# Around the memory output projection: two low halves move to GpSimd, all squares are added by VectorE, and the mean moves two products on

### What is the reference?

```python
def _rmsnorm(x, g):
    y = x * lax.rsqrt(jnp.mean(x * x, axis=-1, keepdims=True) + RMS_EPS)
    return y * g

h = h + mixed @ w_out
h = h + _memory_attention(_rmsnorm(h, g_mem_q), _rmsnorm(mem, g_mem_kv), w_q_mem, w_kv_mem, w_o_mem)
h = h + (silu(n @ w_ffn_gate) * (n @ w_ffn_up)) @ w_ffn_down      # n = _rmsnorm(h, g_ffn)
return _rmsnorm(h, g_final)
```

### What was edited?

In steps 0 to 2, ScalarE writes the two quarters A12 and A22 times their gain into a new float32 tile `normed`, and GpSimd subtracts the high halves from it (`lows`), where VectorE did so from `h`. GpSimd adds no squares any more: VectorE adds all sixteen after its last sum T4. ScalarE squares all sixteen after the projection, the first two before the group and the others, four at a time, behind the group's first three snapshots, the last two behind the fourth. The mean is taken after the seventh product of the first group instead of after the fifth. The waits are adapted.

```diff
--- before.py
+++ after.py
@@ -57,6 +57,7 @@
 
 LEFT = {"A11": 0, "S1": 1, "S2": 2, "S4": 3, "S3": 4, "A12": 5, "A22": 6}
 SPLIT_AS = tuple(LEFT)
+POOL_LO = ("A12", "A22")
 QUARTERS = ("A11", "A21", "A22", "A12")
 RIGHT = ("B11", "T1", "T2", "B22", "T3", "B21", "T4")
 SLOT = (0, 1, 2, 3, 0, 1, 2)
@@ -311,6 +312,8 @@
 
         _, cells_g, cells_u, cells_s = phase(
             ("pad_c", [P, 2 * T], F32), *[(f"cells_{n}", [P, 2, 2, HALF], F32R) for n in "gus"])
+
+        (_, normed) = phase(("pad_n", [P, 25 * T + HALF], F32), ("normed", [P, 3, 2, HALF], F32))
 
         def left(name, k):
 
@@ -387,7 +390,7 @@
             sem("ms_full"), sem("mx_ready"), sem("mp_exp"), sem("mr_ready"), sem("mp_ready"))
         mt_full, mt_hi, mt_lo, mav_full, om_hi, om_lo = (
             sem("mt_full"), sem("mt_hi"), sem("mt_lo"), sem("mav_full"), sem("om_hi"), sem("om_lo"))
-        n21_s, sum_s = sem("n21_s"), sem("sum_s")
+        n21_s, sum_s, nlo_pool, normed_s = sem("n21_s"), sem("sum_s"), sem("nlo_pool"), sem("normed_s")
         b11_in, f2_in, b21_in, t_made = sem("b11_in"), sem("f2_in"), sem("b21_in"), sem("t_made")
         prod, snapped, c_read = sem("prod"), sem("snapped"), sem("c_read")
         c22_made, tile1_made, silu_ready, gr_made = sem("c22_made"), sem("tile1_made"), sem("silu_ready"), sem("gr_made")
@@ -612,14 +615,22 @@
                 pool.wait_ge(summed, 2 * KT + q + 1)
                 pool.tensor_tensor(part, part, sq[:, blk(q % 2, HALF)], ALU.add).then_inc(summed, 1)
 
+            def lows(n):
+
+                for m, name in enumerate(POOL_LO):
+                    hi, lo = left(name, n)
+                    pool.wait_ge(normed_s, 2 * n + m + 1)
+                    pool.wait_ge(nhi_ready, 2 * KT + 7 * n + SPLIT_AS.index(name) + 1)
+                    pool.tensor_tensor(lo, normed[:, n, m, :], hi.bitcast(F32), ALU.subtract).then_inc(nlo_pool, 1)
+
             for b in range(2):
                 pool.wait_ge(w_rounded, W_FF - 1 + b)
                 for part in range(4):
                     at = blk(part, 2 * P)
                     ins = pool.tensor_tensor(w_lo[:, b, at], stage[:, b, at], w_hi[:, b, at].bitcast(F32), ALU.subtract)
                 ins.then_inc(w_split, 1)
-                for q in (range(3), range(3, 8))[b]:
-                    add_square(q)
+                for n in ((0,), (1, 2))[b]:
+                    lows(n)
 
             with pool.Fori(0, GROUPS) as g:
                 for pos, name in enumerate(RIGHT):
@@ -1094,14 +1105,16 @@
                     for p, w in enumerate((w_hi, w_hi, w_lo)):
                         for k in range(4):
                             if first and not up and k in (0, 3) and p < 2:
-                                made = 7 * k + SPLIT_AS.index(name) + 1 if k else 21
+                                made = (7, 5)[p] * k + SPLIT_AS.index(name) + 1 if k else (21, 15)[p]
                                 pe.wait_ge((nhi_ready, nlo_ready)[p], 2 * KT + made)
+                                if p and k == 0:
+                                    pe.wait_ge(nlo_pool, 6)
                             ins = pe.matmul(ps[:, bank, :], w[:, b, c + k * P:c + (k + 1) * P], left(name, k)[p == 1],
                                             start=(opening and p == 0 and k == 0), stop=(closing and p == 2 and k == 3), skip_group_check=True)
                             if p == 0 and k == 0:
                                 ins.then_inc(w_begun, 1)
                     ins.then_inc(prod, 1)
-                    if first and not up and pos == 4:
+                    if first and not up and pos == 6:
                         mean(4 * KT + 1)
 
             seven(0, False, True)
@@ -1634,11 +1647,10 @@
                 src, g = residual(n, 1)
                 act.wait_ge(bank_free, B_OM + 4 * n + 2)
                 act.activation(unrounded("S3", n), src, ACT.Copy, scale=g).then_inc(n21_s, 1)
-                if n == 1:
-                    square(0, 0)
-                    square(0, 1)
                 if n == 3:
                     right_hi(0, 0, True)
+                if n == 3:
+                    act.wait_ge(nlo_pool, 6)
                 left_hi(n, "S1")
                 if n == 0:
                     om_weights(0)
@@ -1647,14 +1659,11 @@
                 left_hi(n, "S2")
                 left_hi(n, "S4")
                 left_hi(n, "S3")
-                left_hi(n, "A12", 3)
-                left_hi(n, "A22", 2)
-                if n == 1:
-                    square(0, 2)
-                    square(0, 3)
-                if n == 2:
-                    for c in range(4):
-                        square(1, c)
+                for m, (name, c) in enumerate((("A12", 3), ("A22", 2))):
+                    left_hi(n, name, c)
+                    if n < 3:
+                        src, g = residual(n, c)
+                        act.activation(normed[:, n, m, :], src, ACT.Copy, scale=g).then_inc(normed_s, 1)
 
             def snapshot(g, up, which, pos, first=False):
 
@@ -1676,19 +1685,28 @@
                 snapshot(g, up, 0, 0, begun)
                 right_hi(g, 4)
                 if begun:
-                    square(2, 2)
-                    square(2, 3)
+                    square(0, 2)
+                    square(0, 3)
+                    square(1, 0)
+                    square(1, 1)
                 snapshot(g, up, 1, 1)
                 right_hi(g, 5)
                 if begun:
-                    square(3, 0)
-                    square(3, 1)
+                    square(1, 2)
+                    square(1, 3)
+                    square(2, 0)
+                    square(2, 1)
                 snapshot(g, up, 2, 2)
                 right_hi(g, 6)
                 if begun:
+                    square(2, 2)
+                    square(2, 3)
+                    square(3, 0)
+                    square(3, 1)
+                snapshot(g, up, 3, 4)
+                if begun:
                     square(3, 2)
                     square(3, 3)
-                snapshot(g, up, 3, 4)
                 if ending:
                     plain_hi(W_FF // 2 * 16 + 16, W_DOWN, range(2))
                     return
@@ -1767,8 +1785,8 @@
 
             right_hi(0, 2, True)
             right_hi(0, 3, True)
-            square(2, 0)
-            square(2, 1)
+            square(0, 0)
+            square(0, 1)
             group(0, False, True)
             group(1, True, True)
             with act.Fori(1, FPAIRS - 1) as i:
@@ -2312,10 +2330,11 @@
                 left_sum(n, "S4", 3, "S2", ALU.add)
                 left_lo(n, "S4")
                 left_lo(n, "S3")
-                left_lo(n, "A12", 3)
-                left_lo(n, "A22", 2)
+                if n == 3:
+                    left_lo(n, "A12", 3)
+                    left_lo(n, "A22", 2)
             right_sum(0, "T4")
-            for n in (2, 3):
+            for n in range(4):
                 for c in range(4):
                     add_square(n, c)
```

### What does the profiler show before the change?

One profiled execution on the slowest core, in us unless ns is written; L12 is line 12 of the kernel. 1 busy time (PEld: TensorE's weight loads), 2 busy tenths in 40 slices (PEclk: granted clock), 3 DMA queues, 4 the chain that ended last, 5 costly groups with the idle time before them and its releaser, 6 DMA issues. The chain is left out here.

```text
span 1761.2 us, 24802 instructions
## 1 busy us (share of the span) xinstructions
PE 1691.2 (96%) x8246; PEld 1363.0 (77%) x8246; DVE 1143.4 (65%) x1701; ACT 906.7 (51%) x1537; POOL 807.4 (46%) x932
## 2 busy tenths in 40 slices
PE   6899999999999999999999988999999999999997
PEld 5877777777778777777887876788888888777885
DVE  7636774677467754776644779566566655777864
ACT  6435883588359846873312446434333333545644
POOL 4532312232223131234555225667666765566766
PEclk9999999999999999999999999999999999999999
DMA  5231121112111211245312000222322232725313
GB/s 206 90 108 38 41 66 56 38 40 68 56 37 41 68 57 42 89 153 216 120 48 96 25 25 30 90 90 90 112 96 89 90 126 99 272 80 190 135 51 116
DMA packets 68429, 157.64 MB, mean 90 GB/s; under 512 B 8048, under 2 KB 19568, under 8 KB 68208
## 3 DMA queue, kind: packets, MB, share of 16 engines
q1 hardware_dynamic: 49104, 117.35, 19.4%
q10 hardware_dynamic: 19232, 39.07, 6.8%
HBM read 117.86 MB, written 37.49 MB: 88 GB/s over the span
## 5 line engine op out<-in xcount | busy, mean ns | idle before, releaser
L589 POOL TENSOR_SCALAR w_hi<-w_stage 128x512 fp32r<-128x512 f32 x122 | 82.1, 691 | 630.4 <-issue 317.2
L594 POOL TENSOR_TENSOR w_lo<-w_stage,w_hi 128x256 fp32r<-128x256 f32 x244 | 223.7, 947 | 5.1
L630 POOL TENSOR_TENSOR w_lo<-w_stage,w_hi 128x256 fp32r<-128x256 f32 x176 | 175.8, 1018 | 109.0 <-ACT w_hi L1602 107.8
L691 PE MATMUL ps<-n_hi,w_hi 128*128 128x512 f32 x792 | 211.9, 403 | 8.1 <-POOL w_lo L594 3.8
L691 PE MATMUL ps<-n_lo,w_hi 128*128 128x512 f32 x792 | 205.3, 394 | 0.0
L691 PE MATMUL ps<-n_hi,w_lo 128*128 128x512 f32 x792 | 205.0, 394 | 0.0
L691 PEld LDWEIGHTS ps<-n_hi,w_hi 128*128 128x128 f32 x792 | 147.0, 191 | 40.9 <-issue 5.9
L691 PEld LDWEIGHTS ps<-n_lo,w_hi 128*128 128x128 f32 x792 | 147.2, 189 | 30.1 <-issue 0.2
L691 PEld LDWEIGHTS ps<-n_hi,w_lo 128*128 128x128 f32 x792 | 146.3, 188 | 29.5
L1665 ACT ACTIVATE snap<-ps 128x512 f32<-128x512 f32 x88 | 52.6, 597 | 178.9 <-PE ps L1099 178.9
L1387 ACT ACTIVATE pt<-ps 128x256 fp32r<-128x256 f32 (+3 forms) x96 | 77.8, 810 | 106.9 <-PE ps L785 106.8
(11 more groups left out here) (328 smaller groups left out, 3920.0 us busy)
## 6 DMA issues: line engine op xcount, KB each, us to landing
w_stage<-weights_in SPq DMA_DIRECT2D x110, 512.0 KB, 3.4
w_stage<-weights_in SPq DMA_DIRECT2D x44, 256.0 KB, 3.6
hidden_scratch<-u_f SPq DMA_DIRECT2D x44, 256.0 KB, 4.4
n_lo<-hidden_scratch SPq DMA_DIRECT2D x34, 256.0 KB, 5.4
gates_scratch<-raw ACTq DMA_DIRECT2D x16, 512.0 KB, 3.0
hidden_scratch<-sq SPq DMA_DIRECT2D x27, 256.0 KB, 4.8
w_stage<-weights_in SPq DMA_DIRECT2D x24, 192.0 KB, 3.1
o_scratch<-o_sum ACTq DMA_DIRECT2D x64, 64.0 KB, 2.2
```

Of the source, the lines that this page charges most:

```text
L589: ins = pool.tensor_scalar(w_hi[:, b, at], stage[:, b, at], 1.0, 1.0, ALU.mult, ALU.mult)
L594: ins = pool.tensor_tensor(w_lo[:, b, at], stage[:, b, at], w_hi[:, b, at].bitcast(F32), ALU.subtract)
L630: ins = pool.tensor_tensor(w_lo[:, b, at], right(name)[:, blk(part, 2 * P)], w_hi[:, b, at].bitcast(F32), ALU.subtract)
L691: ins = pe.matmul(bank, w[:, b, c:c + P], mv(k), start=(first and n == 0), stop=(last and n == total - 1))
```

### How fast was the old version?

| | us |
|---|---|
| median of 3 runs | 1764.02 (1763.54 to 1765.22) |
| the profiled execution's own time | 1763.03 |
| its span in the profile | 1761.2 |
| TensorE matmul busy | 1691.2 (96%) |
| VectorE busy | 1143.4 (65%) |
| ScalarE busy | 906.7 (51%) |
| GpSimd busy | 807.4 (46%) |

### Did it help?

The edit hardly moved the run time (+0.38%).

With the change the kernel takes 1770.04 us (median of 8 runs, 1768.09 to 1773.70), before 1762.94 us (median of 8, 1760.90 to 1765.22). The ratio is 1.0038, with a 95% interval of 1.0028 to 1.0048: slower by 6.7 us, between 4.9 and 8.5 us. The spans of the two profiled executions are 1767.0 and 1761.2 us.

A forecast was written before the change was run, and what follows sets the result against it. TensorE was taken to bound the kernel; the next group's second product near 1117.6 instead of 1112.04, plus 0.6 us for slow matmuls, summed to +6.2 us: 1770.0 us, range 1766.0 to 1773.5.

The forecast's parts named there:

- The projection gains 2.6 us: Projection's last step and group's weights come about 2.6 us sooner; third product starts at about 1090.2 instead of 1092.85.
- VectorE's sixteen additions of squares take 18.5 us: On VectorE after its last sum: sixteen additions at 1.16 us, from about 1089.5, ending near 1108.
- The third to seventh product put the mean at 1104.3 us at the earliest: First group: five products of about 2.8 us allow the mean at 1104.3; taken as 1107, 5.6 us later than 1101.44.
- the chain takes 10.6 us: Mean's start to next group's second product, through VectorE, factors, table load, rounding, GpSimd: 10.6 us, no slack.
- Slow matmuls behind the new wait may cost 0.6 us: After TensorE's wait of over 5 us at the next group's second product, slow first matmuls may cost 0.6 us.
- The way to the other side: Projection's 3.05 and 1.83 us waits vanish with another 1 us, additions run unslowed: about 1762 us; faster by over 0.2%: 0.08.

### Why was the prediction right?

The forecast was 1770.0 us, with a sum of 6.2 us slower, and the kernel took 1770.04 us, 6.7 us slower by the ratio. The mechanism was the forecast one; that the figures agree so closely is in part luck, since the forecast counted from 1764.0 us for the kernel before (1762.94 us here), and several terms were off to both sides. The main cause is that the mean of the squares starts 7.2 us later (68.62 us after the projection's first addition, before 61.44), while the next group's second low half hangs on it through VectorE, ScalarE's factors, a table load, a rounding and GpSimd. That chain had nothing to spare: in the kernel before TensorE already stood 0.26 us for its end. TensorE therefore stood 4.96 us, and then ran most of its next product at 1.2 GHz (4.40 us for it instead of 2.8). Moving the mean two products later in the kernel before, and nothing else, gave the same 4.96 us wait and 6.5 us more time. That place alone made the mean 5.5 us later; in the changed kernel the five products ahead of it took 3.8 us more on top, and the sooner start of the third product took 2.1 us off again.

Point by point:

- *The projection gains 2.6 us: the third product of the first group starts that much sooner.* It started 2.08 us sooner. That ScalarE's extra copies would use up what VectorE saves in the first steps was right, and a little too mild: VectorE stood 1.06 and 2.00 us for ScalarE, TensorE's last projection step began 0.28 us later than before, and the right-hand sums ahead of VectorE's last step began 1.05 us sooner instead of 1.41. The sums themselves gained about what was forecast: one of the three fell from 1.78 to 0.68 us, the one that ran while GpSimd was idle. The Trainium skill, page "SBUF — State Buffer", section "SBUF: two separate sides", says that a GpSimd operation and a VectorE operation with two SBUF inputs share a port pair and shut each other out; the trace agrees, 0.68 us alone and 1.79 us beside GpSimd's subtractions.
- *VectorE's sixteen additions of squares take 18.5 us and end near 1108.* They took 16.26 us (1090.46 to 1106.72). The forecast took the pace of the kernel before, whose eight additions ran beside GpSimd at 1.16 us each; in the changed kernel the last six, with GpSimd idle for most of them, took 5.16 us, 0.86 each.
- *The third to seventh product put the mean at 1104.3 us at the earliest; with the additions and late snapshots (ScalarE's copies that free TensorE's result banks) it is taken at 1107.* It started at 1109.02 (1108.62 if counted from the same point as before). What held it was not the additions, done 2.3 us before, but the products: the third ran partly at the lower clock of 1.2 GHz behind a 3.10 us wait (granted 0.83 from 1092 to 1100 us), and the fourth and fifth waited 0.58 and 1.22 us for snapshots that stood in ScalarE's queue behind squares. Those squares in turn waited for the additions, as forecast. Putting the mean back after the fifth product in the changed kernel still left it 5.1 us slower than before, with TensorE standing 3.17 us for the last addition. So the later place and the sixteen additions on VectorE each suffice for most of the loss.
- *From the mean to the next group's second product the chain takes 10.6 us.* It took 9.62 us, because VectorE, no longer busy with the next sums, took up the mean's result 1.91 us after its start instead of 2.87 us. So a later mean (7.2 us instead of 5.6) and a shorter chain almost cancelled, which the forecast did not foresee: the second product came 6.2 us later, against 5.6 forecast.
- *Slow matmuls behind the new wait may cost 0.6 us.* By the next group's third product the delay had grown from 6.20 to 7.19 us, so 1.0 us. The profile before already showed more than 0.6 us: behind its 3.05 us wait the product took 4.11 us (1083.63 to 1087.74) instead of 2.8. The Trainium skill, page "TensorE: Matmul & The Clock Gate", section "What's actually happening", says that the clock is throttled by default and that activity releases it. The trace agrees: behind the 4.96 us wait matmuls start 0.43 us apart (1.2 GHz), by the next product 0.23 us apart (2.4 GHz), and the granted clock from 1112 to 1126 us is 0.88.
- *The way to the other side: the projection gains more, and the mean slips by less than that.* It did not happen. The wait before the third product grew from 1.83 to 3.10 us instead of vanishing. With the move of the low halves alone (the first eight squares and their additions left out, the mean back after the fifth product) the time was between 2.8 us less and 0.2 us more than before. So there was not enough to gain to pay for the mean.

That the delay goes through the order of ScalarE's queue was shown by putting the next group's roundings ahead of the factors: the 4.96 us wait went. But 3.50 us of wait came up at the next product, for a snapshot behind the same factors; only 1.6 us returned in the trace, and with 5.6 us more than before the time could not be told from the changed kernel's. The chain behind the mean has two ends of nearly equal length, and cutting one hands the wait to the other.

### What carries over to other kernels?

Before moving an operation in an engine's queue, follow what hangs on its result to the next wait of the bounding engine and read that wait: 0.26 us of idle, with that chain's last link as the releaser, means that the chain has no slack, and each microsecond by which its end comes later is paid in full (here the end came 6.2 us later and the kernel lost 6.7 us). Engines with free time are not free when their queue is in order: a square that waits for an addition holds up the snapshot behind it, and a norm factor holds up a rounding that does not need it. When a change moves two things that each suffice for the loss, undo them singly and together; undoing one alone makes it look innocent (with the mean put back alone, 5.1 us of the loss stayed).

### What was not expected of the hardware?

Equal waits were followed by slow stretches of different length. Behind a wait of 4.96 us the next product took 4.40 us in the changed kernel (1118.64 to 1123.04) and 5.29 us with the mean moved alone (1117.00 to 1122.29), with granted clocks of 0.88 and 0.76 from 1112 to 1126 us; behind one of 2.1 us in the down projection the granted clock was 0.83 over the next 10 us in the profile of before and 1.00 in that of after. In that stretch of the down projection, whose code is the same, the lag of the changed kernel shrank from 7.48 to 5.91 us. So two profiles can differ by some 1.6 us from the clock alone, and a difference in spans has to be read stage by stage. What decides the length of a slow stretch no run here shows.
